# A gMLP and Mamba-2 block on eight cores: final norm in place, and GpSimd sums the squares of the next pass

**Trace summary.** How to read it: one execution, slowest core, us unless ns; L and a number is a source line. 1 busy time by engine, 2 the same in 40 slices (tenths; PEclk the granted TensorE clock), 3 DMA queues, 4 the chain that set the end, 5 groups by cost and what they waited for, 6 DMA issues and landing times.

```text
span 3006.1 us, 60358 instructions; the slowest of 8 cores (2966.2 to 3006.1 us)
## 1 busy us (share of the span) xinstructions
PE 2880.7 (96%) x21390; PEld 1961.4 (65%) x21390; DVE 1578.6 (53%) x2600; ACT 1365.5 (45%) x2875; POOL 348.8 (12%) x652
## 2 busy tenths in 40 slices
PE   7999899999999999998999999999989999999996
PEld 2444577666676777775666777777756667777774
DVE  4877877567665221346676652213566766611124
ACT  5576575656654111135656642111356566421111
POOL 2111110111011111110111111111101011111111
PEclk9999999999999999999999999999999999999998
DMA  9988867687777998887777878888876767677884
GB/s 211 198 137 170 180 103 120 117 152 127 123 139 113 157 153 138 161 166 144 130 156 118 141 111 162 153 143 146 171 162 129 149 116 130 124 120 125 155 156 107
DMA packets 124428, 429.23 MB, mean 143 GB/s; under 512 B 13952, under 2 KB 14208, under 8 KB 121056
## 3 DMA queue, kind: packets, MB, share of 16 engines
q0 software_dynamic: 90000, 327.33, 67.4%
q1 hardware_dynamic: 34128, 97.96, 11.2%
HBM read 736.54 MB, written 15.97 MB: 250 GB/s over the span
## 4 chain that ended last, share of the span: by engine, by line
PE 76%; DVE 9%; issue 5%; DMA 5%; ACT 4%; DVEq 0%; SPq 0%; ACTq 0%; POOLq 0%
PE ps L693 67%; PE ps L714 5%; DVE sb_cacc L1266 3%; DMA sb_ybuf<-x_all 2%; DMA sb_ring<-wn 1%; DMA out<-sb_e 1%; PE ps L830 1%; DVE sb_hT L1149 1%; DVE sb_xdec L1284 1%; DVE sb_vm L1149 1%; DVE sb_H L1309 1%; PE ps L780 1%; ACT sb_cacc L962 1%; ACT sb_e L1064 0%; PE ps L818 0%
## 5 line engine op out<-in xcount | busy, mean ns | idle before, releaser
L693 PE MATMUL ps<-sb_hT,sb_ring 128*128 128x384 bf16 (+2 forms) x11520 | 1697.7, 306 | 33.4 <-ACT sb_szb L938 15.9
L693 PEld LDWEIGHTS ps<-sb_hT,sb_ring 128*128 128x128 bf16 x11520 | 1120.6, 98 | 528.1 <-issue 58.0
L594 POOL DMA_DIRECT2D sb_ring<-wn x624 | 330.6, 531 | 2597.9 <-PE ps L693 2198.3
L1266 DVE SCALAR_TENSOR_TENSOR sb_cacc<-sb_xpre,sb_cols,sb_cacc 128x640 f32<-128x640 f32 (+1 forms) x576 | 479.2, 833 | 229.0 <-ACT sb_cacc L962 187.1
L693 PE MATMUL ps<-sb_ybuf,sb_ring 128*128 128x256 bf16 (+1 forms) x3072 | 425.1, 299 | 0.0
L1241 DVE TENSOR_TENSOR sb_dec<-sb_dec,ps 128x384 f32<-128x384 f32 x192 | 93.6, 487 | 613.2 <-PE ps L693 613.2
L693 PE MATMUL ps<-sb_vm,sb_ring 128*128 128x256 bf16 (+2 forms) x2688 | 409.6, 312 | 0.0
L980 ACT ACTIVATE sb_dec<-ps,sb_cols 128x384 f32<-128x384 f32 x192 | 100.8, 528 | 618.7 <-PE ps L693 618.6
L693 PEld LDWEIGHTS ps<-sb_ybuf,sb_ring 128*128 128x128 bf16 x3072 | 300.7, 98 | 116.6
L693 PEld LDWEIGHTS ps<-sb_vm,sb_ring 128*128 128x128 bf16 x2688 | 262.6, 98 | 130.5 <-issue 4.4
L714 PE MATMUL ps<-sb_ring,sb_hT 128*128 128x512 bf16 x960 | 221.1, 384 | 11.0 <-DVE sb_vst L1397 9.9
(11 more groups left out here) (198 smaller groups left out, 2161.6 us busy)
## 6 DMA issues: line engine op xcount, KB each, us to landing
sb_ring<-wn POOLq DMA_DIRECT2D x624, 512.0 KB, 6.9
sb_dec<-acd SPq DMA_DIRECT2D x24, 1280.0 KB, 11.2
sb_ybuf<-x_all SPq DMA_DIRECT2D x48, 256.0 KB, 13.7
sb_ybuf<-x_all SPq DMA_DIRECT2D x32, 320.0 KB, 16.2
out<-sb_scT SPq DMA_DIRECT2D x14, 320.0 KB, 5.0
sb_xpre<-x_all SPq DMA_DIRECT2D x13, 320.0 KB, 7.9
sb_cacc<-x_all SPq DMA_DIRECT2D x12, 320.0 KB, 6.6
out<-sb_yac SPq DMA_DIRECT2D x12, 320.0 KB, 8.8
```

The costliest lines, as they stand in the source:

```text
L594: e.dma_start(out=ring[:, i % NSLOT, :], in_=wn[block_of(name, n)]).then_inc(*on("w%d" % (i % NSLOT), h.weights[i], by=16))
L693: m = e.matmul(pb(b, 0, hi - lo), lhsT=wv[:, kc, :], rhs=rhs[kc][:, lo:hi], start=(kc == 0), stop=(kc == 15))
L1266: e.scalar_tensor_tensor(out=cacc[:, m % NCA, 0:w], in0=xpre[:, m % NCV, t:t + w], scalar=cols[:, C_CW + 32 * t + ci:C_CW + 32 * t + ci + ...
```

**Timings so far.**

| what | value |
|---|---|
| time, median of 3 runs | 3012.1 us (3007.84 to 3511.43) |
| profiled execution | 3007.69 us; span of its slowest core (core 5) 3006.1 us |
| spans of odd cores / even cores | 3002.2 to 3006.1 / 2966.2 to 2970.7 us |
| busy share of the span: TensorE, VectorE, ScalarE, GpSimd | 96%, 53%, 45%, 12% |
| 16 matmuls of 512 columns back to back, in the chain that ended last | 3.45 us |
| 16 of 384 columns and 16 of 256, in the same chain | 2.60 and 1.75 us |

**Task.**

```python
h = rms_norm(x, norm_w)                       # x: (4, 4096, 2048) float32
proj = h @ w_in                               # u, v, z_a | z_b, xBC, dt | gate logits
y_a = silu(z_a) * u * (tril(W_s) @ layer_norm(v) + b)      # within chunks of 128 positions
xbc = silu(causal_depthwise_conv(xBC))        # 4 taps; gives x (32 heads), B and C (8 groups)
y_b = ssd_chunked_scan(x, softplus(dt), -exp(a_log), B, C) + d_skip * x   # state 128, chunk 128
y_b = grouped_rms_norm(y_b * silu(z_b))
merged = sum(sigmoid(gate_logits + b_gate) * (branches @ w_branch))
out = rms_norm(x + merged @ w_out, final_norm_w)
```

**Modification.**

- The final norm of all main passes but the last is written over `xnew` itself instead of into six other places. The waits for these places go; the first unit that writes the same memory in the next pass (`yo` of group 0) waits for the last outputs instead.
- In the state passes the squares of the next pass are added up by GpSimd into one tile, and TensorE sums only that tile, split in two bf16 halves. GpSimd's weight loads and additions stand in one list, in the planned order. The first pass still sums by matmuls.
- The decay rows (`acd`, `dec`) are packed to the width of the pass.
- Some units are planned later: the first transposes and the state sums of the state passes, and the state copies `hb` of passes of 5 chunks.

```diff
+    def summed(self, p):
+        return p > 0
@@ plan_prefix
-                x = t + 5.5 + q * (1.0 if self.nc[p] == 4 else 0.7)
+                x = t + (5.5 if g else 6.2) + q * (1.0 if self.nc[p] == 4 else 0.7)
-            pl.put(at(t + 8.3), "st", p, g, 0)
-            pl.put(at(t + 8.5), "hc", p, g, 0)
+            pl.put(at(t + 8.8), "st", p, g, 0)
+            pl.put(at(t + 9.0), "hc", p, g, 0)
@@ plan_norm
-            if self.early(p):
+            if self.summed(p):
                 pl.put(t_sq + 0.6 + k * step_sq, "na", "x", p, k)
-            if not self.early(p) or k == 15:
-                pl.put(t_sq + 1.2 + k * step_sq, "nx", p, k)
+            if not self.summed(p) or k == 15:
+                pl.put(t_sq + (1.2 if self.early(p) or not self.summed(p) else 1.9) + k * step_sq, "nx", p, k)
@@ plan_main
-            for c, x in enumerate((7.4, 8.8, 9.0, 10.4) if nc == 4 else (7.4, 8.6, 8.8, 10.0, 10.2)):
+            for c, x in enumerate((7.4, 8.8, 9.0, 10.4) if nc == 4 else (7.4, 9.0, 9.2, 10.3, 10.5)):
                 pl.put(at(t + x), "hb", p, g, c)
...
+        nacc = {"x": e2[:, 0, :], "x0": cbs[:], "o": yac[:, 1, :]}
+        def rows_of(h, p):
+            return acd[p - h.np, 0:32 * h.n(p)].rearrange("(r t) -> r t", r=32)
+        def decv(h, p):
+            return wide(dec[:])[:, 0:4 * h.n(p)].rearrange("p (h t) -> p h t", h=4)
+        def norm_sum(h, p):
+            return nacc["x" if h.early(p) else "x0"]
         def fo_place(h, p, d):
-            return (homes[d] if p == h.last else fout[FOUT[d]])[:, 0:h.n(p)]
+            return (homes[d] if p == h.last else xnew[:, d, :])[:, 0:h.n(p)]
@@ gpsimd
-            for i in range(NSLOT, len(h.weights)):
-                load(i)
+            given_back = {}
+            for i, w in enumerate(h.weights[:len(h.weights) - NSLOT]):
+                given_back.setdefault(h.weight_given_back(w), []).append(i + NSLOT)
+            for u in h.sched:
+                for i in given_back.get(u, ()):
+                    load(i)
+                if u[0] == "na" and u[1] == "x" and not h.early(u[2]) and u[3]:
+                    _, what, p, k = u
+                    w = h.n(p)
+                    e.wait_ge(*at("sqp", p, k))
+                    if k > 1:
+                        e.wait_ge(*at("nq", p, k - 1))
+                    e.tensor_tensor(out=norm_sum(h, p)[:, 0:w], in0=norm_sum(h, p)[:, 0:w], in1=sqp[:, k % 2, 0:w],
+                                    op=ALU.add).then_inc(*on("nq", p, k))
@@ scalar, sq and ee
+                    elif p and kc >= 3:
+                        e.wait_ge(*at("nq", p, kc - 2))
...
-                        e.wait_ge(*at("out0", p - 1, 6))
-                        e.wait_ge(*at("out1", p - 1, 7))
+                        e.wait_ge(*at("xn", p - 1, 15, h.ls(p - 1)))
@@ vector, yo and fo
-                    if g == 0:
-                        e.wait_ge(*(at("fo", p - 1, 15) if h.early(p) else at("hT", p, 15)))
+                    if g == 0 and h.early(p):
+                        for d in range(12, 16):
+                            e.wait_ge(*at("out%d" % (d % 4), p - 1, d))
+                    elif g == 0:
+                        e.wait_ge(*at("hT", p, 15))
...
-                    if d in (4, 5) and p < h.last:
-                        e.wait_ge(*at("hT", p + 1, d + 6))
-                    if d >= 6 and p < h.last:
-                        e.wait_ge(*at("out%d" % FOUT[d], p, d - (6 if d < 12 else 4)))
```

More of the change, by code:

```diff
@@ L24 @@
 NCA = 3
-FOUT = (0, 1, 2, 3, 4, 5, 0, 1, 2, 3, 4, 5, 2, 3, 4, 5)
 CONV = ("x", "B", "C")
@@ L166, in plan_norm @@
             pl.put(t_sq + k * step_sq, "sq", p, k)
-            if self.early(p):
+            if self.summed(p):
                 pl.put(t_sq + 0.6 + k * step_sq, "na", "x", p, k)
-            if not self.early(p) or k == 15:
-                pl.put(t_sq + 1.2 + k * step_sq, "nx", p, k)
+            if not self.summed(p) or k == 15:
+                pl.put(t_sq + (1.2 if self.early(p) or not self.summed(p) else 1.9) + k * step_sq, "nx", p, k)
             pl.put(t_sc + k * step_sc, "sc", p, k)
-        pl.put(t_sq + 1.3 + 15 * step_sq, "rs", p)
+        pl.put(t_sq + (1.3 if self.early(p) or not self.summed(p) else 2.0) + 15 * step_sq, "rs", p)
     def plan_main(self, pl, p):
@@ L344, in bank_plan @@
                 banks = [5, 6][:self.ls(u[1]) + 1]
-            elif k == "nx" and u[2] == (15 if self.early(u[1]) else 0):
-                banks = [5, 6 if self.early(u[1]) else 7][:self.ls(u[1]) + 1]
+            elif k == "nx" and u[2] == (15 if self.summed(u[1]) else 0):
+                banks = [5, 6][:self.ls(u[1]) + 1]
             elif k == "da":
@@ L394, in _build @@
     wn = nc.dram_tensor("wn", [NBLK, 128, 2048], F32, kind="ExternalInput").ap()
-    acd = nc.dram_tensor("acd", [4, 32, W], F32, kind="Internal").ap()
+    acd = nc.dram_tensor("acd", [4, 32 * W], F32, kind="Internal").ap()
     wdt_d = nc.dram_tensor("wdt", [128, 512], F32, kind="ExternalInput").ap()
@@ L465, in _build @@
         ps = es.enter_context(nc.psum_tensor("ps", [128, 4096], F32))
-        fout = [e2[:, 0, :], e2[:, 1, :], yac[:, 0, :], yac[:, 1, :]] + [
-            scT[:, a:a + 2].rearrange("p j t -> p (j t)").bitcast(F32) for a in (0, 2)]
         frs = yrs
@@ L478, in _build @@
         residual = [gz[:, 0, :], gz[:, 1, :], cbs[:], e2[:, 1, :], yac[:, 0, :]]
-        nacc = {"x": e2[:, 0, :], "o": yac[:, 1, :]}
+        nacc = {"x": e2[:, 0, :], "x0": cbs[:], "o": yac[:, 1, :]}
         fsq = [sqp[:, 0, :], sqp[:, 1, :], hb0[:, 0:W], hb0[:, W:2 * W]]
@@ L565, in sync @@
                     e.wait_ge(*at("at0", p, h.ls(p)))
-                    e.dma_start(out=acd[p - h.np][:, 0:h.n(p)], in_=gmx[0:32, 0:h.n(p)]).then_inc(*on("as", p, by=16))
+                    e.dma_start(out=rows_of(h, p), in_=gmx[0:32, 0:h.n(p)]).then_inc(*on("as", p, by=16))
                 elif u[0] == "br":
@@ L575, in sync @@
                             e.wait_ge(*at("mg", p - 1, 15))
-                    rows4 = acd[p - h.np][4 * g:4 * g + 4, 0:h.n(p)]
-                    e.dma_start(out=dec[:, :, 0:h.n(p)], in_=rows4.unsqueeze(0).broadcast_to([128, 4, h.n(p)])).then_inc(
+                    rows4 = rows_of(h, p)[4 * g:4 * g + 4, :]
+                    e.dma_start(out=decv(h, p), in_=rows4.unsqueeze(0).broadcast_to([128, 4, h.n(p)])).then_inc(
                         *on("br", p, g, by=16))
@@ L583, in sync @@
                     e.dma_start(out=out_d[:, o:o + h.n(p)], in_=fo_place(h, p, d)).then_inc(
-                        *on("out%d" % FOUT[d], p, d, by=16))
-            for d in (6, 7, 12, 13, 14, 15):
-                e.wait_ge(*at("out%d" % FOUT[d], h.last, d))
+                        *on("out%d" % (d % 4), p, d, by=16))
+            for d in range(12, 16):
+                e.wait_ge(*at("out%d" % (d % 4), h.last, d))
         def gpsimd(e, h):
@@ L651, in tensor @@
                     _, p, kc = u
-                    if h.early(p):
+                    if h.summed(p):
                         bank(u)
@@ L865, in scalar @@
                                     else at("yv", p - 1, 7)))
+                    elif p and kc >= 3:
+                        e.wait_ge(*at("nq", p, kc - 2))
+                    elif p:
+                        e.wait_ge(*at("nx", p - 1, 15))
                     elif kc >= 2:
                         e.wait_ge(*at("nx", p, kc - 2))
-                    elif p:
-                        e.wait_ge(*at("nx", p - 1, 14 + kc))
-                    dst = nacc["x"] if h.early(p) and kc == 0 else sqp[:, kc % 2, :]
+                    dst = norm_sum(h, p) if h.summed(p) and kc == 0 else sqp[:, kc % 2, :]
                     e.activation(out=dst[:, 0:h.n(p)], in_=xtile(h, p, kc), func=AF.Square).then_inc(*on("sqp", p, kc))
@@ L881, in scalar @@
                         lo, hi = h.seg(p, s)
-                        m = e.activation(out=xrs[:, lo:hi], in_=pb(h.bank[("nx", p, 15 if h.early(p) else 0)][s], 0, hi - lo),
+                        m = e.activation(out=xrs[:, lo:hi], in_=pb(h.bank[("nx", p, 15 if h.summed(p) else 0)][s], 0, hi - lo),
                                          func=AF.Ln, bias=EPS, scale=1.0 / D)
@@ L1063, in scalar @@
                         for r in range(2):
-                            m = e.activation(out=e2[64 * r:64 * r + 64, j, 0:w], in_=dec[64 * r:64 * r + 64, 2 * j + r, 0:w],
+                            m = e.activation(out=e2[64 * r:64 * r + 64, j, 0:w], in_=decv(h, p)[64 * r:64 * r + 64, 2 * j + r, :],
                                              func=AF.Exp)
@@ L1074, in scalar @@
                         cs = slice(c * 128, (c + 1) * 128)
-                        m = e.activation(out=dec[:, hl, cs], in_=dec[:, hl, cs], func=AF.Relu,
+                        m = e.activation(out=decv(h, p)[:, hl, cs], in_=decv(h, p)[:, hl, cs], func=AF.Relu,
                                          bias=acum[:, c, 4 * g + hl:4 * g + hl + 1], scale=-1.0)
@@ L1081, in scalar @@
```

(17 more changed lines are left out.)

**Predicted.** The odd cores set the end with TensorE busy 96% of their span, so savings count where it waits or does needless work; 14 + 13.6 - 7, about 21 us, gave 2990 us, range 2970 to 3012.

**Effect.** Faster: a run takes 0.75% less time than it did.

The changed kernel takes 2988.1 us (median of 4 runs, lowest 2986.6) against 3011.2 us. The ratio is 0.9925, with a 95% interval of 0.9903 to 0.9948, so it is faster by 23 us, less than 2%. Executions in which all cores of one die run longer are left out of the ratios, the stages, the traces and the times given for the kernel before on the chip of a run; the other medians count them, and where they lift one by more than 3 us the lowest time of the run is given instead.

A forecast was written before the change was run, and what follows sets the result against it.

The forecast's parts named there:

- The boundaries between main passes: Ends of the two earlier main passes: norm in place ends the output waits that idle TensorE; 7 us each, 14 us.
- the lower clock: Around the two main-pass boundaries: the window table shows a TensorE clock of 0.99 and 0.87 beside the idle time.
- up to 13.6 us, as TensorE is nearly full there: State passes: 96 of 112 square-summing matmuls go, 15.6 us, less about 2 for four small sums that remain.
- The take-back of 7 us on VectorE: First half of each state pass: 60 GpSimd additions may cost VectorE about 1.2 us each; its free time leaves 7 us lost.
- The forecast's way to a slower kernel: Slowed VectorE holds the conv chain: 72 us extra, half reaching TensorE, 36 against 28, ending near 3020 us.
- GpSimd's weight loads, queued behind the additions, would not show: GpSimd's queue: weight loads behind the additions have a ring of seven slots and should not show.
- The packed rows: Decay rows without gaps: change nothing on the odd cores, whose main passes fill the row.

**Why the prediction was right in its time and wrong in its parts.**

The time was forecast as 2990 us, and 2988.1 us was measured. That agreement is luck, a sum of errors that cancel. The forecast gave the main passes 14 us and the state passes 13.6 less 7 us; in the mean of the odd cores the main passes gained 48 us, and the state passes lost 30.

**The main cause.** The kernel got faster because TensorE stopped waiting in the main passes of the odd cores, which set the end. Two parts of the change do this, each shown by itself on the kernel before: writing the final norm in place alone gave 2987.4 us, and planning the state copies later alone gave 2988.7 us, beside 3009.3 us of the kernel before on the same chip. Summing the squares on GpSimd worked against both: with the sums put back on TensorE and all the rest kept, the kernel took 2960.3 us, so this part costs 28 us. In the main passes of the odd cores the norm alone gives 21 us and the copies alone 19 us; the other 8 of the 48 us come only with the parts together and are not assigned. The sums account for 26 of the 30 us that the state passes lost.

**The boundaries between main passes: mechanism right, size too small.** The forecast put 7 us on each of two boundaries, 14 us, from TensorE's idle time of 4 and 8 us in two stretches of 40 us. The norm in place alone took 21 us from the odd cores' main passes and 22 us from the time. The first stretch, 1320 to 1360 us, cut the stall in two: from 1340 to 1380 us TensorE worked 30.08 of 40 us at a granted clock of 0.87, so it stood 9.9 us and not 4. The forecast named the lower clock, but its 7 us do not even cover the idle time of the second boundary, 7.9 us; the clock was given no price. With the norm in place alone both stretches, 1340 to 1380 and 2180 to 2220 us, show 39.98 us at 1.00.

**The state copies: no term at all.** The forecast passed over the later plan of the copies. In the kernel before ScalarE stood 88.2 us before them for VectorE's update of the state. The z activations that empty PSUM came behind them, and TensorE waited 15.9 us for these. With the copies planned later alone ScalarE stands 16.6 us, TensorE's wait for z activations is gone, and the main passes are 19 us shorter. The row of ScalarE's 88.2 us was in the trace of before; a busy share of 45% gave no hint of it. An engine that stands for one operand holds back what stands next in its order, as the z activations here, however low its busy share.

**The step that failed outright: "up to 13.6 us, as TensorE is nearly full there".** TensorE was busy 387.5 of 408 us in the state passes, yet less work for it hardly shortened them. Taking some 13 us (an estimate by the rates of the table) of the same sum matmuls away from the variant with sums on TensorE gave back 3.5 us at most (2960.3 to 2956.7 us, on two chips that differ by some 6 us in the kernel before). TensorE stood longer instead, 27.5 for 23.3 of 408 us, at a mean granted clock of 0.96 for 0.98. That the conv chain, ScalarE to VectorE to ScalarE to the transposes, holds the pace is read from the waits and from the next point, where longer conv steps on VectorE lengthened the stage; no run made that chain shorter than in the kernel before.

**The take-back of 7 us on VectorE: far too small.** The mechanism was seen rightly, in the last microseconds of the kernel, where a VectorE operation takes 2.1 us beside a GpSimd addition and 0.87 us alone. In the state passes the conv steps rose from 749 to 844 ns and from 883 to 1012 ns. With GpSimd's additions cut to 16 columns, order and waits kept, they fell back to 750 and 883 ns, and the odd cores began their main passes at 520.8 instead of 541.0 us: 20 us, not 7. A part of the 20 us may be ScalarE's wait for the additions themselves, which fell from 19.2 to 12.6 us. The free time of VectorE, 4 to 13 us of 40, did not hide the longer steps. The forecast's way to a slower kernel, 72 us of extra VectorE work of which half reaches TensorE, was nearer to the truth in what it costs than in its terms: the conv steps took 30 us more, about 0.5 us for each of the 60 additions and not 1.2, and about two thirds of that came through. It only met a larger gain than forecast. That GpSimd's weight loads, queued behind the additions, would not show held: TensorE waited for no weight load in the state passes.

The Trainium skill, page "SBUF — State Buffer", section "SBUF: two separate sides", calls the port pair that VectorE and GpSimd share "an exclusive lock, not a bandwidth split". The trace agrees in size: a multiply of the state with a median of 0.415 us took 1.56 us beside an addition of 1.17 us, so it lost 1.15 us, about the whole addition. It does not agree in order: by the same sentence of the Trainium skill whichever of the two starts first gets the pair, and here the record of the multiply begins 0.10 us ahead of that of the addition (179.23 and 179.33 us), yet the multiply is the one that was held up.

**What of the loss stays open.** Even with narrow additions the state passes end 6 us later than with the sums on TensorE (520.8 against 514.7 us). ScalarE's wait for whoever sums its squares does not explain it: 12.6 us for GpSimd with narrow additions, 11.7 us for TensorE with the sums there. TensorE's wait for the SiLU of B is 25.4 us in the one and 13.7 us in the other; what lengthens it, no run tells apart.

**The packed rows: right.** No effect on the odd cores was forecast. Packed alone, the rows leave the time where it was (lowest 3004.5 against 3003.4 us on the same chip), though this takes some 95 us from the even cores, whose row loads land in 9.6 instead of 16.2 us.

**What to carry to other kernels.**

A forecast that hits the time may still be wrong in every term; split the span at marks that both traces have, and compare stage by stage. A stage in which an engine is 95% busy is not proven to be bound by it: see whether the engines that feed it stand in a chain, and price a saving there only after a run that makes the work smaller. Before moving work to GpSimd, look at what VectorE runs at that moment; a low busy share of GpSimd does not make its time free. And test the parts of a change one by one: without the sums on GpSimd this one would have taken 2960.3 instead of 2988.1 us.

**What the runs showed of the hardware.**

- A GpSimd addition over 512 columns of SBUF cost a VectorE multiply about its own length where the two met: 1.15 us lost beside an addition of 1.17 us. Over the state passes the 60 additions cost the conv steps 30 us, about 0.5 us each. Additions of 16 columns leave VectorE's conv steps at 750 ns; without any they take 749 ns.
- TensorE's granted clock was lower behind its own gaps. In the kernel after, 16 matmuls of 512 columns that follow a gap of 2.19 us take 5.30 us at a mean granted clock of 0.68, and those that follow a gap of 3.47 us and four small matmuls take 5.94 us at 0.61; such a group without a gap takes 3.62 us at 1.00 (timeline of TensorE, core 5). Part of each slow group thus ran at the lower of the two levels, 1.2 instead of 2.4 GHz, and the gaps of 2.19 and 3.47 us cost a further 1.7 and 2.3 us.

```profile
178.36 3.62 PE L714 MATMUL ps<-sb_vm,sb_ring 128*128 128x512 bf16 x16
...
184.51 5.30 PE L714 MATMUL ps<-sb_vm,sb_ring 128*128 128x512 bf16 x16 [2.19 <-ACT sb_cacc L985]
...
193.61 1.01 PE L816 MATMUL ps<-sb_xdec,sb_btok 128*128 128x256 bf16 x4 [3.47 <-DVE sb_xdec L1306]
194.42 5.94 PE L714 MATMUL ps<-sb_vm,sb_ring 128*128 128x512 bf16 x16
```

- A load of 1 MB of decay rows into 128 partitions lands in 16.2 us in the median when the rows leave gaps in memory and in SBUF, and in 9.6 us when they are packed, at the same number of bytes (even cores, 24 loads). Which of the two gaps costs the time is not told apart.
